# Loads, rotation angles and the last projection reordered at the two ends of a one-core transformer kernel

**Trace summary.** The page is one execution under the profiler, slowest core; times in us unless marked ns, Lnnn a source line. Parts: engine busy times, 40 slices in busy tenths (PEclk is TensorE's granted clock), DMA queues, the critical chain, the costliest instruction groups (busy, mean ns, idle before and its releaser), DMA issues. The chain is left out here.

```text
span 1762.1 us, 28514 instructions
## 1 busy us (share of the span) xinstructions
PE 1717.1 (97%) x10554; PEld 1487.8 (84%) x10554; DVE 1260.3 (72%) x2359; ACT 966.4 (55%) x1634; POOL 20.4 (1%) x20
## 2 busy tenths in 40 slices
PE   7999999999999999999999999999999999899998
PEld 6888899998888888888899989788878878767887
DVE  6666787567876667666876668766677896886775
ACT  5444565565554446444645565555556556563474
POOL 1000000000000000000000000000000000000000
PEclk9999999999999999999999999999999999999999
DMA  7545555634545454554556425455544544203531
GB/s 309 191 179 197 196 192 182 232 137 184 188 183 199 179 215 156 196 196 179 209 195 235 174 108 216 168 190 189 202 181 157 202 147 176 107 2 144 203 120 60
DMA packets 29906, 311.66 MB, mean 177 GB/s; under 512 B 3312, under 2 KB 3696, under 8 KB 4848
## 3 DMA queue, kind: packets, MB, share of 16 engines
q1 hardware_dynamic: 28944, 307.18, 46.7%
q0 software_dynamic: 864, 3.15, 0.5%
HBM read 309.26 MB, written 1.05 MB: 176 GB/s over the span
## 5 line engine op out<-in xcount | busy, mean ns | idle before, releaser
L492 ACT ACTIVATE region_r<-ring 128x1024 fp32r<-128x1024 f32 x505 | 525.1, 1055 | 356.1 <-PE psum L888 334.2
L498 DVE TENSOR_TENSOR ring_r<-ring,region_r 128x1024 fp32r<-128x1024 f32 x497 | 593.7, 1221 | 129.8 <-ACT region_r L492 124.8
L888 PE MATMUL psum<-xs_r,region_r 128*128 128x256 f32 (+2 forms) x3160 | 581.0, 331 | 2.7 <-ACT region_r L492 1.2
L888 PEld LDWEIGHTS psum<-xs_r,region_r 128*128 128x128 f32 (+1 forms) x3160 | 467.2, 189 | 65.2 <-issue 7.7
L888 PE MATMUL psum<-region_r 128*128 128x512 f32 (+3 forms) x1056 | 330.7, 381 | 0.0
L888 PE MATMUL psum<-xs_r,ring_r 128*128 128x256 f32 x2344 | 317.0, 278 | 0.0
L888 PEld LDWEIGHTS psum<-xs_r,ring_r 128*128 128x128 f32 x2344 | 303.5, 188 | 15.8
L888 PE MATMUL psum<-region_r,xs_r 128*128 128x512 f32 (+2 forms) x1056 | 272.2, 351 | 6.5 <-DVE region L2727 3.0
L888 PEld LDWEIGHTS psum<-region_r 128*128 128x128 f32 (+2 forms) x1056 | 193.1, 185 | 36.3 <-DVE region_r L2407 0.6
L888 PEld LDWEIGHTS psum<-region_r,xs_r 128*128 128x128 f32 x1056 | 183.4, 189 | 36.9 <-ACT xs_r L1821 4.8
L888 PE MATMUL psum<-ring_r,region_r 128*128 128x512 f32 (+1 forms) x472 | 169.4, 375 | 0.0
(11 more groups left out here) (255 smaller groups left out, 1560.0 us busy)
## 6 DMA issues: line engine op xcount, KB each, us to landing
ring<-in_weights SPq DMA_DIRECT2D x192, 1536.0 KB, 6.3
gpost<-in_posts POOLq DMA_DIRECT2D x6, 512.0 KB, 4.1
cst<-in_const SPq DMA_DIRECT2D x1, 1213.0 KB, 23.0
xs<-in_mem SPq DMA_DIRECT2D x1, 1024.0 KB, 5.8
x<-in_x SPq DMA_DIRECT2D x1, 1024.0 KB, 8.3
out<-x SPq DMA_DIRECT2D x2, 512.0 KB, 2.6
pars<-in_par SPq DMA_DIRECT2D x1, 368.0 KB, 6.3
p<-in_par SPq DMA_DIRECT2D x1, 206.0 KB, 23.0
```

The costliest lines, as they stand in the source:

```text
L492: eng.activation(unit.high, unit.raw, ACT.Copy).then_inc(h_ready, 1)
L498: eng.tensor_tensor(unit.low, unit.raw, unit.high.bitcast(F32), ALU.subtract).then_inc(l_ready, 1)
L888: ins = pe.matmul(bank, lhsT, rhs, start=start, stop=stop)
```

**Starting point.**

| | before |
|---|---|
| median of 3 runs | 1763.72 us (1763.35 to 1766.14) |
| the profiled execution's own time | 1763.85 us |
| its span in the profile | 1762.1 us |
| granted TensorE clock, mean | 0.996 of full speed |
| PE busy | 1717.1 us, 97% |
| PEld busy | 1487.8 us, 84% |
| DVE busy | 1260.3 us, 72% |
| ACT busy | 966.4 us, 55% |
| POOL busy | 20.4 us, 1% |

**Computes.**

```python
def first_block(x, mem, positions, ...):
    cos, sin = rope_tables(positions)
    for l in range(DEPTH):                                   # DEPTH = 2
        h = rms_norm(x, ffn1_norm_pre[l])
        x = x + 0.5 * rms_norm(swiglu(h, ffn1_w_in[l], ffn1_w_out[l]), ffn1_norm_post[l])
        h = rms_norm(x, mix_norm_pre[l])
        y = token_mixer(h, mem, cos, sin, mem_norm[l], ...)
        x = x + rms_norm(y, mix_norm_post[l])
        ...                                                  # a second feed-forward
    return x

def token_mixer(h, mem, cos, sin, mem_g, ..., w_mem_kv, ...):
    ...                                                      # cos and sin turn q and k here
    mkv = (rms_norm(mem, mem_g) @ w_mem_kv).reshape(b, m_len, 2, MEM_HEADS, MEM_HEAD_DIM)
    s_m = jnp.einsum('bshd,bmhd->bhsm', q_m, mkv[:, :, 0]) * (MEM_HEAD_DIM ** -0.5)
    ...

def moba_layer(x, ...):                                      # the last layer of all
    ...
    return x + jnp.einsum("bsf,fd->bsd", o.astype(x.dtype), w_out.astype(x.dtype))
```

**Change tried.** Six things are changed, and no arithmetic.

- Loads: `mem` comes first, as one transfer for each token tile with a semaphore of its own, and the positions come after the second weight chunk. `x` is loaded by token tile too, behind the first weight chunk.
- The four transposed blocks of `mem` get a PSUM bank each (2 to 5) in place of two banks in turn.
- VectorE's angle steps move from before the scaling of `mem` to between the two tiles of the first normalized `x` in layer 0, with a counter of their own.
- In layer 0, TensorE transposes one tile of `x` after the first head and the other after the second, as the later layer does already.
- The last four rows of weights of the second token tile go by column half: all of the left, then all of the right.
- Each column half of the output has a store of its own, four in all.

```diff
 FRONT = Jobs()
-FRONT.norm("mem")
+for n in range(2 * NT):
+    FRONT.put(2 + n, "norm", "mem", *divmod(n, 2))
...
             first = P + 1
+            sp.dma_start(xs[:, 0, :], mem_in[:, 0]).then_inc(mem_here[0], 16)
+            sp.dma_start(cst[:, 0:first], const[:, 0:first]).then_inc(ident_in, 16)
+            sp.dma_start(xs[:, 1, :], mem_in[:, 1]).then_inc(mem_here[1], 16)
+            sp.dma_start(pars[:, :], par).then_inc(par_in, 16)
+            sp.dma_start(ring[:, 0, :], weights[0]).then_inc(w_full[0], 16)
+            for i in range(NT):
+                sp.dma_start(x[:, i, :], x_in[:, i]).then_inc(x_here[i], 16)
+            sp.dma_start(ring[:, 1, :], weights[1]).then_inc(w_full[1], 16)
             sp.dma_start(rope_out[:, 0, :].bitcast(I32), pos_in[0].partition_broadcast(P)).then_inc(pos_here, 16)
-            sp.dma_start(cst[:, 0:first], const[:, 0:first]).then_inc(ident_in, 16)
-            sp.dma_start(xs[:, :, :], mem_in).then_inc(mem_here, 16)
-            sp.dma_start(pars[:, :], par).then_inc(par_in, 16)
-            sp.dma_start(x[:, :, :], x_in).then_inc(x_here, 16)
-            for s in range(SLOTS):
+            for s in range(2, SLOTS):
                 sp.dma_start(ring[:, s, :], weights[s]).then_inc(w_full[s], 16)
...
                 for half in range(2):
+                    cols = slice(half * 512, (half + 1) * 512)
                     Job("odd_out", 2 * i + half).wait_emptied(sp)
-                sp.dma_start(out[:, i], x[:, i, :]).then_inc(stored, 16)
-            sp.wait_ge(stored, 16 * NT)
+                    sp.dma_start(out[:, i, cols], x[:, i, cols]).then_inc(stored, 16)
+            sp.wait_ge(stored, 16 * 2 * NT)
...
                     for h in range(3):
-                        if h == 1 and lay[0]:
-                            norm(("ffn", f), k, [0])
-                        elif h == 2:
-                            norm(("ffn", f), k, [1] if lay[0] else range(NT))
+                        if h:
+                            norm(("ffn", f), k, [h - 1])
                         feature_tile(Job("mk", h), w[:, h * MTILE:], hmT)
...
             odd_rows(1, range(0, 4))
             odd_rows(0, range(6, 8))
-            odd_rows(1, range(4, 8))
+            odd_rows(1, range(4, 8), True)
...
                     elif source is x:
                         act_.wait_ge(x_ready, NT * (k - 1) + i + 1)
+                    if k < 2:
+                        act_.wait_ge((mem_here, x_here)[k][i], 16)
                     own(act_.activation(junk, source[:, i, :], ACT.Square, accum_out=ss[:, i:i + 1]))
...
-            act_.wait_ge(mem_here, 16)
             norm(0, xs)
...
-                if i == 0:
-                    act_.wait_ge(x_here, 16)
-                norm(1, tiles=[i])
+            norm(1)
             split(U_FFN1, 0, AHEAD)
...
-            def norm(name, k, gain, dst=None, scale=None, tiles=range(NT)):
+            def norm(name, k, gain, dst=None, scale=None, tiles=range(NT), between=None):
...
                     turned(0, 1)
                     if scale == "late":
                         scaled(1, k)
+                if between is not None:
+                    between()
                 if 1 in tiles:
                     turned(1, 0)
                     turned(1, 1)
...
-            dve.wait_ge(pos_here, 16)
-            dve.wait_ge(ident_in, 16)
-            ang, turns_ = rope_in[:, 0, :], rope_in[:, 1, :]
-            own(dve.tensor_copy(ang, rope_out[:, 0, :].bitcast(I32)))
-            own.settle()
...
+            angle_step = Own(dve, sem("angle_step"), 0)
+
+            def angles():
+
+                dve.wait_ge(pos_here, 16)
+                dve.wait_ge(ident_in, 16)
+                ang, turns_ = rope_in[:, 0, :], rope_in[:, 1, :]
+                angle_step(dve.tensor_copy(ang, rope_out[:, 0, :].bitcast(I32)))
+                angle_step.settle()
...
-            dve.wait_ge(x_here, 16)
+            dve.wait_ge(x_here[0], 16)
             scaled(0, 1)
...
-                ffn(0, 1 + 3 * lay[0], A("g1"))
+                ffn(0, 1 + 3 * lay[0], A("g1"), None if lay[0] else angles)
```

More of the change, by code:

```diff
@@ L711, in build @@
         ident_in, const_in, par_in, par2_in = (sem(n) for n in ("ident_in", "const_in", "par_in", "par2_in"))
-        x_here, mem_here, pos_here = sem("x_here"), sem("mem_here"), sem("pos_here")
+        x_here, mem_here = ([sem(f"{name}{i}") for i in range(NT)] for name in ("x_here", "mem_here"))
+        pos_here = sem("pos_here")
         x_ready = sem("x_ready")
@@ L2379, in post_step, with ffn @@
                                              ALU.mult, ALU.add).then_inc(x_ready, 1)
-            def ffn(f, k, gain):
+            def ffn(f, k, gain, between=None):
                 if f == 0:
-                    norm(("ffn", f), k, gain, scale="first")
+                    norm(("ffn", f), k, gain, scale="first", between=between)
                 first = U_FFN2 if f else U_FFN1
@@ L2759, in _ @@
             own(dve.memset(Pc.rearrange("p i h n -> p (i h n)"), 0.0))
-            dve.wait_ge(pos_here, 16)
-            dve.wait_ge(ident_in, 16)
-            ang, turns_ = rope_in[:, 0, :], rope_in[:, 1, :]
-            own(dve.tensor_copy(ang, rope_out[:, 0, :].bitcast(I32)))
-            own.settle()
[L2766 to L2782, removed]
+            angle_step = Own(dve, sem("angle_step"), 0)
[5 more added lines that the diff above has]
+                angle_step.settle()
+                angle_step(dve.tensor_scalar(ang, ang, C("inv"), None, ALU.mult))
+                angle_step.settle()
+                angle_step(dve.tensor_scalar(turns_, ang, 1 / (2 * np.pi), MAGIC, ALU.mult, ALU.add))
+                angle_step.settle()
+                angle_step(dve.tensor_scalar(turns_, turns_, MAGIC, None, ALU.subtract))
+                for part in TWO_PI:
+                    angle_step.settle()
+                    angle_step(dve.scalar_tensor_tensor(ang, turns_, -part, ang, ALU.mult, ALU.add))
+                angle_step.settle()
+                angle_step(dve.tensor_scalar(sin_angle, ang, PI_BELOW, -PI_BELOW, ALU.min, ALU.max))
+                angle_step(dve.tensor_scalar(ang, ang, np.pi / 2, None, ALU.add))
+                angle_step.settle()
+                angle_step(dve.tensor_scalar(turns_, ang, np.pi, -2 * np.pi, ALU.is_gt, ALU.mult))
+                angle_step.settle()
+                angle_step(dve.tensor_tensor(ang, ang, turns_, ALU.add))
+                angle_step.settle()
+                dve.tensor_scalar(cos_angle, ang, PI_BELOW, -PI_BELOW, ALU.min, ALU.max).then_inc(trig_in, 1)
```

**Outcome.** The edit hardly moved the run time (+0.17%).

The changed kernel takes 1766.44 us (median of 20 runs, 1764.43 to 1772.96), the kernel before 1764.18 us beside it (20 runs, 1761.42 to 1770.14). The ratio is 1.0017 with a 95% interval of 1.0010 to 1.0025: about 3 us slower (1.8 to 4.4). The profiled execution took 1768.39 us, with a span of 1766.6 us and a mean granted clock of 0.992.

What follows compares the result with a forecast made beforehand. TensorE, busy for 97% of the span, was taken as the bound, leaving its idle time at the two ends: about 3.8 us net at the start plus 0.4 us at the end, 4.2 us, giving 1759.5 us, range 1757.5 to 1761.6.

Steps and rivals of the forecast that it cites:

- The first tile of `mem` lands 3 us earlier: Start: with the first 512 KB memory tile loaded ahead of all else, Square's wait ends near 4.5 instead of 7.54.
- VectorE's multiplications of `mem` by the gains end near 11, the first weight chunk decides, and the key products start near 11.5 instead of 15.65: Start: gains end near 11, 2.96 MB of loads arrive at about 10.7, landing 0.9 later; key products start 4.1 us earlier.
- The positions land near 17.5: Start: the positions, needed by the angle steps now ahead of the second tile of `x`, arrive near 17.5 us.
- The 4.4 us of angle steps end near 23 and hold the low parts up by 0.7 us, so the 15.1 us from the first key product to the feed-forward hardly change: Before the feed-forward: angles end as the second head's products finish; 0.7 us possible delay, 0.4 us of transpose waits saved.
- Behind the first feed-forward product all simply shifts: After the first feed-forward product, at 30.74 before the change: a stream of TensorE products that should simply shift.
- The end gains 0.4 us, by a last store of half the size: End: the last store carries 256 KB instead of 512 KB, of about 3 us from issue to span end; gain 0.4 us.
- The strongest way to the other side: Start and end: late positions stall VectorE in the angles, feed-forward no earlier, four small stores cost 0.5 us more; 1764.2 us.

**Why the prediction was wrong.**

The cause first. The change moves VectorE's angle steps, twelve short instructions in a chain that make the rotation angles, to a place where GpSimd runs four subtractions (they make the low parts of the first weight pieces and of the first token tile). Each of the first four steps waits for one of them: 2.23, 2.33, 1.24 and 1.24 us in place of about 0.3 each. The twelve steps take 10.2 us instead of 4.4, and the second token tile, and with it the feed-forward, waits behind them. With GpSimd's four subtractions taken away (ScalarE wrote zeros in their place) and the steps at the same place, they took 4.4 us, the feed-forward started at 27.48 instead of 32.47, and the kernel was faster than the one before (ratio 0.9982, 0.9971 to 0.9993) where the change made it slower (1.0017, 1.0010 to 1.0025). The Trainium skill, page "SBUF — State Buffer", section "Who interferes with whom", says that VectorE's copy, cast and tensor_scalar can take a pair of memory ports that GpSimd uses too, and that whichever comes second blocks until the first instruction has ended; the trace agrees, with a cast of 2.23 us beside GpSimd and 0.29 us without it. That it is these ports for which the steps wait, no run here shows by itself.

Point by point:

- *The first tile of `mem` lands 3 us earlier.* Right: its Square, ScalarE's first work on it, starts at 4.74 us instead of 7.54.
- *VectorE's multiplications of `mem` by the gains end near 11, the first weight chunk decides, and the key products start near 11.5 instead of 15.65.* Right in direction, 0.8 us too good. ScalarE waited another 1.03 us for the second tile of `mem`, the gains ended at 12.24, and they, not the chunk, released the products at 12.28: 3.4 us gained. (The loads up to the chunk's end add up to 3.06 MB, and not to 2.96 as reckoned; by the same slices that is 0.2 us later, and it did not count, as the gains ended last.)
- *The positions land near 17.5.* They landed near 19.5. By the rows that held the steps up by 0.3 us only, since VectorE came free for them at 19.3.
- *The 4.4 us of angle steps end near 23 and hold the low parts up by 0.7 us, so the 15.1 us from the first key product to the feed-forward hardly change.* This is the step that failed. The 4.4 us were read in a stretch where GpSimd did nothing, and carried to one where it runs its four subtractions from 19.34 to 26.61. The steps took 10.2 us and ended at 29.78. The 15.1 us became 20.2, and the feed-forward started at 32.47, where the forecast came to 26.9.
- *Behind the first feed-forward product all simply shifts.* Not with 6.27 us of idle TensorE ahead of it. The granted clock fell from 1.00 to 0.50, from 2.4 to 1.2 GHz, and the first eight products took 3.67 us instead of 2.19. With transposes that nothing reads put into the idle stretch, the clock stayed at 1.00 and they took 2.10 at a start as late. So the loss at the start is 1.7 us of later start and 1.5 us of half clock, 3.2 us in all.
- *The end gains 0.4 us, by a last store of half the size.* Right: 4.2 us from the last product's start to the end of the span became 3.7, nearly all of it behind the issue of the last store (3.0 us became 2.5). This is read from the traces; the end was not run alone.
- *The strongest way to the other side* was a VectorE that stalls in the angle steps with the second tile of `x` behind them. That is what happened, but by GpSimd and not by late positions. It was priced at a feed-forward no earlier than before and 0.5 us lost at the end; the feed-forward came 1.7 us later, its first products ran at half clock, and the end gained.

3.2 us lost at the start less 0.5 gained at the end is 2.7 us, and the runs say 3.0 (1.8 to 4.4). The other parts of the change do not cost: with the positions loaded earlier and the angle steps moved to VectorE's idle stretch before GpSimd begins, the kernel took 0.9978 of the time before (0.9966 to 0.9989), and with positions and steps put back to the very front 0.9979 (0.9970 to 0.9988).

**What to carry to other kernels.**

A duration read in one stretch holds in another only if the engines that can hold the instruction are as quiet there; before a VectorE step is moved, look at what GpSimd does at the new place. The trace of the kernel before had the sign: two VectorE subtractions that began beside GpSimd's took 2.21 us there, where two of the same form took 1.29 with GpSimd done. A small step put between a producer and the consumer on the critical path is to be priced with its whole chain behind it, idle TensorE and the clock it loses included. A good place for such steps was an idle stretch of their own engine with GpSimd idle too: behind the multiplications of `mem` by its gains the same twelve steps took 4.3 us, and the kernel was faster than before the change (ratio 0.9978).

**What the runs showed of the hardware that was not expected.**

- The profile counts the time in which VectorE is held as busy time of the instruction, not as idle time: a cast of 128x256 shows 2.23 us where it shows 0.29 without GpSimd. The views of waits name no wait for GpSimd there.
- A chain of dependent short steps did not get through between two GpSimd instructions: four steps were held by four instructions one after another, and took 7.0 us for 1.2 us of work.
- VectorE's subtraction of two operands in SBUF is held too: two of them took 3.26 us beside GpSimd's subtractions instead of 1.29. Its multiplication of an operand in PSUM by gains in SBUF was not: two of them took 1.29 us with GpSimd at work and 1.28 with GpSimd idle.
